# Every fourth subtraction of streamed weights computed by GpSimd

## The chip, the cores and the metric

One Trainium2 chip, all 8 cores. Each core runs the same program on its own 64 of the 512 tokens and streams all weights from HBM for itself. The metric is the device time of the slowest core in microseconds. A core has five engines with a queue each: TensorE (PE), VectorE (DVE), ScalarE (ACT), GpSimd (POOL) and SyncE (SP), which issues nearly all DMAs here. They wait for each other on semaphores.

## What is computed

One block of a diffusion backbone in float32, with D_MODEL 2048, 512 tokens and 256 context tokens. The core of the reference:

```python
def _mixer(u, rows, h0_f, h0_b, w_in, ...):
    xa, ya, xb, xc, gl = jnp.split(u @ w_in, [I_YA, I_XB, I_XC, I_G], axis=-1)
    h_f, h_b = _bidir_rglru(xa, ...)                       # convolution, gates, two scans
    lru_out = ((h_f + h_b).astype(u.dtype) * jax.nn.gelu(ya)) @ w_lru_out
    pool_out = _multiscale_pool(xb, rows, w_pool, pool_scale)
    four_out = _fourier_mix(xc, w_fourier)
    g_lru, g_pool, g_four = jnp.split(jax.nn.sigmoid(gl + b_gate), N_BRANCHES, axis=-1)
    merged = g_lru * lru_out + g_pool * pool_out + g_four * four_out
    return merged @ w_out, h_f, h_b
...
        mod = silu_c @ w_ada[l] + b_ada[l]
        sh1, sc1, g1, sh2, sc2, g2 = jnp.split(mod[:, None, :], N_ADA, axis=-1)
...
        x = x + g1 * mix
        x = x + g2 * _swiglu(_modulate(_rms_norm(x, norm2_g[l]), sh2, sc2), w_ffn_in[l], w_ffn_out[l])
    return _rms_norm(x, norm_f_g)
```

## The kernel before, in words

**Weights as a stream.** The weights come in 368 entries, in the order of the list `ORDER`: 128 x 2048 float32 (1 MiB) for most, 128 x 512 for 52 small ones. SP issues one DMA for each entry (L611, L608 for the small ones) into one of six slots of the buffer `w_raw`; late in the program five more slots (`late_raw`) come free. Before a DMA, SP waits until what last lay in the slot has been used.

**Units, high and low halves.** TensorE multiplies in the type float32r, so a weight is split into a rounded high half and the rest. An entry is split into units of 1024 columns (a small entry is one unit of 512); there are 482, counted through the whole program by `u`. ScalarE writes the high half of unit `u` into one of four places of `w_hi` (L826, semaphore `hi_done`) after waiting for the unit four before to be used (`unit_used`). VectorE subtracts it from the raw weights and writes the low half over them (L1052, `lo_done`; `w_lo` and `late_lo` are the names of the same memory in the other type). TensorE waits for `lo_done` (L664 for panels, L689 for wide entries), multiplies by both halves (L671 and L672, or L698 to L701) and counts up `unit_used`. All three go through the units in the same order.

**Entries without units.** Some panel entries are multiplied as plain float32 (`native`, L659). 64 entries `ada_v` are multiplied and summed by VectorE alone (L1062, one instruction over 2048 columns with the row `c_row`).

**Stages.** (1) 32 entries of panels `ada` (8 of them native) for the first modulation, with the input's norms beside them; (2) a mixing stage of 164 entries, in which `wide` entries (all tokens), panels and `ada_v` alternate by the string `MIX`, and VectorE also does the convolutions (L1167, L1169), the scans (L1178 to L1187), the sum of both directions (L1193 to L1198); (3) 24 entries of panels `gate_lru` and `lru` and 16 of `out`; (4) after the second norm 88 entries of `ff_gate` and `ff_up` and 44 of `down`, in which VectorE has little but subtractions.

**What sets the order.** The function `plan()` simulates costs on the host (`T_LOW` 1.14 for a subtraction of 1024 columns, `T_VEC` 2.2 for an `ada_v`) and places the other tasks (scans, splits, evacuations) between the entries on each engine. GpSimd has no work in the kernel.

Of the kernel before, what the change touches and what calls it, by code (L numbers as in the profile page):

```python
# [19 lines left out]
F32 = mybir.dt.float32  # L20
F32R = mybir.dt.float32r
ALU = mybir.AluOpType
# [30 lines left out]
HI_RING = 4  # L53
# [67 lines left out]
def native(entry):  # L121

    return entry in MIX_NATIVE or (entry[0] == "panel" and entry[2] in NATIVE.get(PANELS[entry[1]][0], ()))


def width(entry):

    if entry[0] == "wide" or (entry[0] == "panel" and PANELS[entry[1]][0] == "pool"):
        return SMALL
    return ENTRY  # L130


def units(entry):

    if entry[0] == "ada_v" or native(entry):
        return []
    w = min(UNIT, width(entry))
    return [(a, w) for a in range(0, width(entry), w)]


def stream_order():


    vec = [("ada_v", a, t) for a in ADA_V for t in range(KT)]
    wide = [("wide", g, q) for g in range(GROUPS + HEADS) for q in range(4)]
    mixer = entries_of(MIXER)
    mixed = [{"v": vec, "w": wide}.get(kind, mixer).pop(0) for kind in MIX]
    assert not vec and not wide and not mixer
    return entries_of(ADA) + mixed + entries_of(TAIL + OUT + FFN + DOWN)
# [8 lines left out]
ORDER = stream_order()  # L158


UNITS_BEFORE, NATIVE_BEFORE, VEC_BEFORE = {}, {}, {}
# [235 lines left out]
    return UNITS_BEFORE[entry] + len(units(entry))  # L397


class Chain:  # L400


# [9 lines left out]
def build(nc, stream, small, gate_weights, x_all_in, x_own_in, prm_in, c_row_in, const_in, out):  # L412
    with ExitStack() as stack:
# [11 lines left out]
        def new(name, shape, dt=F32):  # L425
            return place(name, region(4 * int(np.prod(shape))), shape, dt)
# [5 lines left out]
        w_hi = new("w_hi", [HI_RING, UNIT], F32R)  # L432
# [101 lines left out]
        def sem(name):  # L534
            return stack.enter_context(nc.semaphore(name))
# [4 lines left out]
        x_landed = [sem(f"x_landed{s}") for s in range(4)]  # L540
        gate_w_landed, out_stored = sem("gate_w_landed"), sem("out_stored")
        act_chain, dve_chain = sem("act_chain"), sem("dve_chain")
        hi_done, lo_done, unit_used = sem("hi_done"), sem("lo_done"), sem("unit_used")
        native_used, ada_v_done, res_landed, normed = sem("native_used"), sem("ada_v_done"), sem("res_landed"), sem("normed")
        c_hi, c_ready = sem("c_hi"), sem("c_ready")
        filled, cvec_ready, nabs_ready, z_ready = sem("filled"), sem("cvec_ready"), sem("nabs_ready"), sem("z_ready")
# [19 lines left out]
        def has_landed(eng, entry):  # L566
            slot, count, _ = SLOT[entry]
            eng.wait_ge(landed[slot], 16 * count)

        def columns(part, entry, first, n):  # L570

            here = SLOT[entry][0][0]
            if here < RING * ENTRY:
                return (w_raw, w_lo)[part][:, here + first:here + first + n]
            return late[here // ENTRY - RING][part][:, first:first + n]

        def raw(entry, first, n):
            return columns(0, entry, first, n)

        def lows(entry, first, n):  # L580
            return columns(1, entry, first, n)

        block = stack.enter_context(nc.Block())
# [40 lines left out]
        def _(pe):  # L624
            def stationary(p, k):

                what, j, _ = PANELS[p]
                if what == "ada":
                    return c_parts[:, k, :], (c_ready, 1)
                if what in ("xb", "ya", "gate_pool", "gate_four", "gate_lru"):  # L630
                    return u2[:, k, :], (own_lo, 1)
                if what == "pool":
                    return pooled2[:, j, :], (pooled_lo, 1)
                if what == "four":
                    return four2[:, k, :], (four_lo, GROUPS)
                if what == "lru":
                    return lru2[:, k, :], (lru_lo, HEADS)
                if what == "out":
                    return merged2[:, k, :], (merged_lo, k // PT + 1)
                if what in ("ff_gate", "ff_up"):  # L640
                    return v2[:, k, :], (v_lo, k // PT + 1)
                return h2[:, k, :], (hid_lo, k // PT + 1)

            def panel(entry):
                _, p, c = entry
                what, j, n = PANELS[p]
                last_k = {"pool": 1, "four": GROUPS, "lru": HEADS, "down": HT}.get(what, KT) - 1
                if c == 0 and p >= 2:

                    pe.wait_ge(evacuated, p - 1)  # L650
                if native(entry):
                    has_landed(pe, entry)
                    for i in range(KC):
                        k = c * KC + i
                        rows, ready = stationary(p, k)
                        if k == 0:

                            pe.wait_ge(*ready)
                        ins = pe.matmul(bank[:, p % 2, :], rows.bitcast(F32), raw(entry, i * PW, PW), start=k == 0, stop=k == last_k)  # L659
                    ins.then_inc(native_used, 1)  # L660
                u = UNITS_BEFORE[entry]
                for first, w in units(entry):

                    pe.wait_ge(lo_done, u + 1)  # L664
                    for i in range(w // PW):
                        k = c * KC + first // PW + i
                        rows, ready = stationary(p, k)
                        if i == 0:

                            pe.wait_ge(*ready)  # L670
                        pe.matmul(bank[:, p % 2, :], rows, w_hi[:, u % HI_RING, i * PW:i * PW + PW], start=k == 0, stop=False)  # L671
                        ins = pe.matmul(bank[:, p % 2, :], rows, lows(entry, first + i * PW, PW),  # L672
                                        start=False, stop=k == last_k)
                    ins.then_inc(unit_used, 1)
                    u += 1

            def wide(entry):

                _, g, q = entry
                u = UNITS_BEFORE[entry]  # L680
                if q == 0 and g == 0:

                    pe.wait_ge(c_row_ready, 1)
                if q == 0 and g:

                    pe.wait_ge(wide_out, min(g, GROUPS))
                    if g > GROUPS:
                        pe.wait_ge(conv_done, g - GROUPS)
                pe.wait_ge(lo_done, u + 1)  # L689
                for i in range(4):  # L690
                    k = 4 * q + i

                    pe.wait_ge(u_lo_done, k + 1)
                    high = w_hi[:, u % HI_RING, i * P:i * P + P]
                    low = lows(entry, i * P, P)
                    parts = [(4, 0, T)] if g < GROUPS else [(4, 0, T), (5, T, TALL)]
                    for b, a, z in parts:
                        pe.matmul(bank[:, b, 0:z - a], high, u_hi[:, k, a:z], start=k == 0, stop=False)  # L698
                        pe.matmul(bank[:, b, 0:z - a], high, u_lo[:, k, a:z], start=False, stop=False)  # L699
                    for b, a, z in parts:  # L700
                        ins = pe.matmul(bank[:, b, 0:z - a], low, u_hi[:, k, a:z], start=False, stop=k == KT - 1)  # L701
                ins.then_inc(unit_used, 1)
# [93 lines left out]
            for s, (entry, tasks, _, _) in enumerate(STEPS):  # L796
                if s == SQUARE_STEP:
                    squares_sums()
                if s == SPREAD_STEP:
                    spread_c_row()  # L800
                if s in EARLY:
                    for t in tasks:
                        task(*t)
                if entry:
                    if entry[0] == "wide":
                        wide(entry)
                    elif entry[0] == "panel":
                        panel(entry)
                if s not in EARLY:
                    for t in tasks:  # L810
                        task(*t)
# [232 lines left out]
        def _(dve):  # L1044
            link = Chain(dve, dve_chain).link

            def low(entry):

                u = UNITS_BEFORE[entry]
                for first, w in units(entry):  # L1050
                    dve.wait_ge(hi_done, u + 1)
                    dve.tensor_tensor(lows(entry, first, w), raw(entry, first, w),  # L1052
                                      w_hi[:, u % HI_RING, 0:w].bitcast(F32), ALU.subtract).then_inc(lo_done, 1)
                    u += 1

            def ada_v(entry):

# [265 lines left out]
            for s, (entry, _, _, tasks) in enumerate(STEPS):  # L1323
# [14 lines left out]
                for t in tasks:  # L1338
                    task(*t)


# [1 line left out]
def shape_tables(core):  # L1343
# [94 lines left out]
```

## Time and profile before

| | us |
|---|---|
| three runs: median | 1121.56 |
| lowest and highest | 1120.76 and 1123.54 |
| profiled execution: span of the slowest core (core 5) | 1114.4 |
| span of the quickest core (core 4) | 1102.9 |

Of the profiled execution the record holds the spans alone, from a core's first instruction to its last; a run's time is the whole execution on the device, and the median of the three runs lies 7.2 us above the longest span. The page of the profile gives busy times by engine, the span in 40 slices, the DMA queues and the chain of work that ended last; further views of the same trace give busy times in chosen stretches, groups of instructions by line and shape, and the timeline. An engine's idle time is put down to what released it. Matmul spans overlap, so that TensorE's busy time is higher than its work.

### The profile page before, as it was taken

Reading aid. Unit: us, or ns where it says so; the run is one execution under the profiler, and the core shown is the slowest. Engines: PE = TensorE matmul, PEld = TensorE weight load, DVE = VectorE, ACT = ScalarE, POOL = GpSimd, SP = SyncE. Lnnn points to the kernel's source line nnn. Section 1 sums busy time; section 2 is a strip of 40 time slices with the busy share of each in tenths; the row PEclk is TensorE's granted clock in tenths of the full one; section 3 lists DMA queues with packets and bytes.
Section 4 is the critical chain, followed back from the end, with each engine's and each line's share of the span. In section 5 each row is a group of like instructions: output and inputs, shape, how many; then the busy total and the mean of one; then the engine's idle time right before and its main releaser. Section 6 shows DMA issues by size and latency. Waiting matters only on the chain.

```text
span 1114.4 us, 11229 instructions; the slowest of 8 cores (1102.9 to 1114.4 us)
## 1 busy us (share of the span) xinstructions
PE 960.6 (86%) x3896; PEld 660.5 (59%) x3896; DVE 900.1 (81%) x1011; ACT 718.0 (64%) x903; POOL 0.2 (0%) x4
## 2 busy tenths in 40 slices
PE   5999889989889998989988788799998877877786
PEld 3665547767667766656765566566565555545554
DVE  2487798868889989899887797688998777787886
ACT  5565474333557745687488776587887777766665
POOL 0000000000000000000000000000000000000000
PEclk9999989989899998999899898799999999999998
DMA  9999999999998797999899999899999999999994
GB/s 285 334 294 345 344 321 328 340 337 322 330 296 275 265 293 258 315 308 335 297 301 349 345 336 345 314 296 344 346 337 344 342 344 340 340 348 337 343 341 179
DMA packets 55784, 356.41 MB, mean 320 GB/s; under 512 B 6193, under 2 KB 6449, under 8 KB 14769
## 3 DMA queue, kind: packets, MB, share of 16 engines
q1 hardware_dynamic: 54578, 353.61, 93.4%
q10 hardware_dynamic: 1152, 2.10, 0.6%
q8 instruction: 32, 0.52, 0.2%
q14 instruction: 22, 0.18, 0.1%
HBM read 355.16 MB, written 0.52 MB: 319 GB/s over the span
## 4 chain that ended last, share of the span: by engine, by line
PE 34%; DMA 32%; DVE 21%; ACT 8%; issue 5%; SPq 0%; DVEq 0%; ACTq 0%
DMA w_raw<-in_stream 28%; PE bank L671 8%; DVE w_lo L1052 7%; PE bank L672 6%; PE bank L659 5%; ACT w_hi L826 4%; DVE w_raw L1062 3%; PE bank L698 3%; DMA late_raw<-in_stream 3%; PE bank L699 2%; PE bank L701 2%; DVE late_lo L1052 2%; PE bank L779 1%; PE bank L712 1%; PE bank L747 1%
## 5 line engine op out<-in xcount | busy, mean ns | idle before, releaser
L826 ACT ACTIVATE w_hi<-w_raw 128x1024 fp32r<-128x1024 f32 (+1 forms) x336 | 317.2, 985 | 244.5 <-DMA w_raw<-in_stream 166.6
L1052 DVE TENSOR_TENSOR w_lo<-w_raw,w_hi 128x1024 fp32r<-128x1024 f32 (+1 forms) x336 | 368.8, 1138 | 116.4 <-ACT w_hi L826 115.6
L1052 DVE TENSOR_TENSOR late_lo<-late_raw,w_hi 128x1024 fp32r<-128x1024 f32 x146 | 171.9, 1221 | 39.4 <-ACT w_hi L826 38.9
L671 PE MATMUL bank<-w_hi,v 128*128 128x512 f32 x352 | 157.3, 447 | 36.1 <-DVE w_lo L1052 12.2
L826 ACT ACTIVATE w_hi<-late_raw 128x1024 fp32r<-128x1024 f32 x146 | 146.4, 1052 | 38.9 <-DMA late_raw<-in_stream 34.6
L1062 DVE SCALAR_TENSOR_TENSOR w_raw<-w_raw,c_row 128x2048 f32<-128x2048 f32 x64 | 145.6, 2285 | 18.8 <-DMA w_raw<-in_stream 18.8
L698 PE MATMUL bank<-u_hi,w_hi 128*128 128x512 f32 x320 | 120.5, 377 | 21.0 <-DVE w_lo L1052 13.3
L671 PEld LDWEIGHTS bank<-w_hi,v 128*128 128x128 f32 x352 | 67.2, 191 | 101.5 <-DVE w_lo L1052 37.6
L699 PE MATMUL bank<-u_lo,w_hi 128*128 128x512 f32 x320 | 109.1, 357 | 0.0
L659 PE MATMUL bank<-w_raw,u 128*128 128x512 f32 x208 | 96.0, 609 | 7.2 <-DVE u L1285 5.4
L671 PE MATMUL bank<-w_hi,h 128*128 128x512 f32 x176 | 78.5, 446 | 26.2 <-DVE w_lo L1052 14.9
L701 PE MATMUL bank<-u_hi,w_lo 128*128 128x512 f32 x320 | 93.0, 356 | 0.0
L698 PEld LDWEIGHTS bank<-u_hi,w_hi 128*128 128x128 f32 x320 | 62.8, 196 | 41.3 <-issue 15.9
L672 PE MATMUL bank<-w_lo,v 128*128 128x512 f32 x192 | 75.9, 395 | 0.0
L671 PE MATMUL bank<-w_hi,u 128*128 128x512 f32 x132 | 60.0, 455 | 18.1 <-DVE w_lo L1052 7.3
L712 PEld LDWEIGHTS bank<-const,turned 128*128 128x128 f32 x520 | 68.3, 193 | 10.7 <-issue 5.8
L659 PEld LDWEIGHTS bank<-w_raw,u 128*128 128x128 f32 x208 | 39.8, 195 | 50.0 <-issue 47.0
L699 PEld LDWEIGHTS bank<-u_lo,w_hi 128*128 128x128 f32 x320 | 62.9, 197 | 10.2 <-issue 1.4
L671 PEld LDWEIGHTS bank<-w_hi,h 128*128 128x128 f32 x176 | 33.6, 191 | 59.7 <-DVE w_lo L1052 29.5
L712 PE MATMUL bank<-const,turned 128*128 128x64 f32 x520 | 65.6, 269 | 2.2 <-issue 2.2
L672 PE MATMUL bank<-late_lo,v 128*128 128x512 f32 x160 | 65.0, 406 | 0.0
L844 ACT ACTIVATE turned<-bank 128x512 f32<-128x512 f32 x65 | 38.3, 592 | 32.0 <-PE bank L672 31.3
(193 smaller groups left out, 1317.2 us busy)
## 6 DMA issues: line engine op xcount, KB each, us to landing
w_raw<-in_stream SPq DMA_DIRECT2D x242, 1024.0 KB, 12.7
late_raw<-in_stream SPq DMA_DIRECT2D x74, 1024.0 KB, 25.8
w_raw<-in_small SPq DMA_DIRECT2D x52, 256.0 KB, 9.4
x_all<-in_x_all SPq DMA_DIRECT2D x4, 1536.0 KB, 19.2
gate_w<-in_gate_weights ACTq DMA_DIRECT2D x8, 256.0 KB, 7.6
own_f<-in_x_own SPq DMA_DIRECT2D x1, 512.0 KB, 26.1
x_res<-in_x_own SPq DMA_DIRECT2D x1, 512.0 KB, 13.4
out<-result SPq DMA_DIRECT2D x2, 256.0 KB, 2.1
```

The source lines that it names most:

```text
L659: ins = pe.matmul(bank[:, p % 2, :], rows.bitcast(F32), raw(entry, i * PW, PW), start=k == 0, stop=k == last_k)
L671: pe.matmul(bank[:, p % 2, :], rows, w_hi[:, u % HI_RING, i * PW:i * PW + PW], start=k == 0, stop=False)
L672: ins = pe.matmul(bank[:, p % 2, :], rows, lows(entry, first + i * PW, PW), start=False, stop=k == last_k)
L698: pe.matmul(bank[:, b, 0:z - a], high, u_hi[:, k, a:z], start=k == 0, stop=False)
L699: pe.matmul(bank[:, b, 0:z - a], high, u_lo[:, k, a:z], start=False, stop=False)
L701: ins = pe.matmul(bank[:, b, 0:z - a], low, u_hi[:, k, a:z], start=False, stop=k == KT - 1)
L712: ins = pe.matmul(cols[:, t, :], turned[:, p % 2, t * P:t * P + P], pair, start=True, stop=True)
L747: pe.matmul(bank[:, 6 + g, :], weights, xcv(h)[:, 0:T], start=True, stop=True)
L826: act.activation(w_hi[:, u % HI_RING, 0:w], raw(entry, first, w), ACT.Copy).then_inc(hi_done, 1)
L844: act.activation(turned[:, p % 2, :], bank[:, p % 2, :], ACT.Copy).then_inc(evacuated, 1)
L1052: dve.tensor_tensor(lows(entry, first, w), raw(entry, first, w), w_hi[:, u % HI_RING, 0:w].bitcast(F32), ALU.subtract).then_inc(lo_done, 1)
L1062: dve.scalar_tensor_tensor(src, src, 1.0, c_row[:, :], ALU.mult, ALU.mult, accum_out=mod2[:, a - G1, t:t + 1]).then_inc(ada_v_done, 1)
```

## The change

Units whose number leaves 3 by 4 (`by_pool(u)`) get their low half from GpSimd, the others as before from VectorE. GpSimd's queue is a plain list of these subtractions in the order of the stream, each waiting for `hi_done` of its unit and counting up a semaphore of its own, `lo_pool`. TensorE waits for unit `u` on the one semaphore or the other, with the count of that engine's units so far (`lows_by`). The plan and its costs stay as they are.

```diff
+def by_pool(u):
+    return u % 4 == 3
+
+def lows_by(pool, u):
+    return (u + 1) // 4 if pool else u + 1 - (u + 1) // 4
...
-                    pe.wait_ge(lo_done, u + 1)
+                    pe.wait_ge(lo_pool if by_pool(u) else lo_done, lows_by(by_pool(u), u))
...
             def low(entry):
-                u = UNITS_BEFORE[entry]
-                for first, w in units(entry):
-                    dve.wait_ge(hi_done, u + 1)
-                    dve.tensor_tensor(lows(entry, first, w), raw(entry, first, w),
-                                      w_hi[:, u % HI_RING, 0:w].bitcast(F32), ALU.subtract).then_inc(lo_done, 1)
-                    u += 1
+                for u, (first, w) in enumerate(units(entry), UNITS_BEFORE[entry]):
+                    if not by_pool(u):
+                        dve.wait_ge(hi_done, u + 1)
+                        dve.tensor_tensor(lows(entry, first, w), raw(entry, first, w),
+                                          w_hi[:, u % HI_RING, 0:w].bitcast(F32), ALU.subtract).then_inc(lo_done, 1)
...
+        @block.gpsimd
+        def _(pool):
+            for entry in ORDER:
+                for u, (first, w) in enumerate(units(entry), UNITS_BEFORE[entry]):
+                    if by_pool(u):
+                        pool.wait_ge(hi_done, u + 1)
+                        pool.tensor_tensor(lows(entry, first, w), raw(entry, first, w),
+                                           w_hi[:, u % HI_RING, 0:w].bitcast(F32), ALU.subtract).then_inc(lo_pool, 1)
```

The change lengthens the file, so that lines behind it move: the subtraction on VectorE is L1062 after it, the one on GpSimd L1356, the convolution L1176 and L1178, the scans L1187 to L1196.

The rows below are VectorE's instructions in the mixing stage, before the change: a convolution's last steps (`const` holds its result), the two subtractions of an entry, the split of a branch's result (`lru`), a vector panel (`ada_v`), a small entry's subtraction and a scan's first steps.

```order
L1169 SCALAR_TENSOR_TENSOR const<-bank,prm,const 128x511
L1169 SCALAR_TENSOR_TENSOR const<-bank,prm,const 128x255
L1052 TENSOR_TENSOR w_lo<-w_raw,w_hi 128x1024 x2
L1273 TENSOR_TENSOR lru_100<-lru_f,lru_100 128x64
L1062 SCALAR_TENSOR_TENSOR w_raw,mod_113<-w_raw,c_row 128x2048
L1052 TENSOR_TENSOR w_lo<-w_raw,w_hi 128x512
L1178 SCALAR_TENSOR_TENSOR lb<-lb,xcv_even 128x768
```

And the same place of VectorE's queue after it:

```order
L1178 SCALAR_TENSOR_TENSOR const<-bank,prm,const 128x511
L1178 SCALAR_TENSOR_TENSOR const<-bank,prm,const 128x255
L1062 TENSOR_TENSOR w_lo<-w_raw,w_hi 128x1024
L1282 TENSOR_TENSOR lru_100<-lru_f,lru_100 128x64
L1071 SCALAR_TENSOR_TENSOR w_raw,mod_113<-w_raw,c_row 128x2048
L1062 TENSOR_TENSOR w_lo<-w_raw,w_hi 128x512
L1187 SCALAR_TENSOR_TENSOR lb<-lb,xcv_even 128x768
```

One subtraction of the pair has left; the rest stands in the same order.

In the last stage, around the first use of a pair of `ff_gate` and `ff_up` (`hid_f`), VectorE had before the change, always in pairs:

```order
L1052 TENSOR_TENSOR late_lo_93<-late_raw_92,w_hi 128x1024 x2
L1052 TENSOR_TENSOR w_lo<-w_raw,w_hi 128x1024 x2
L1052 TENSOR_TENSOR late_lo_95<-late_raw_94,w_hi 128x1024 x2
L1052 TENSOR_TENSOR w_lo<-w_raw,w_hi 128x1024 x2
L1113 TENSOR_TENSOR hid_f<-silu_f,bank 128x256
L1052 TENSOR_TENSOR w_lo<-w_raw,w_hi 128x1024 x2
L1134 TENSOR_TENSOR h_66<-hid_f,h_66 128x4x64
```

After it VectorE has there:

```order
L1062 TENSOR_TENSOR late_lo_93<-late_raw_92,w_hi 128x1024
L1062 TENSOR_TENSOR w_lo<-w_raw,w_hi 128x1024 x2
L1062 TENSOR_TENSOR late_lo_95<-late_raw_94,w_hi 128x1024
L1062 TENSOR_TENSOR w_lo<-w_raw,w_hi 128x1024 x2
L1122 TENSOR_TENSOR hid_f<-silu_f,bank 128x256
L1062 TENSOR_TENSOR w_lo<-w_raw,w_hi 128x1024
L1143 TENSOR_TENSOR h_66<-hid_f,h_66 128x4x64
```

And GpSimd's queue, which had none of it:

```order
L1356 TENSOR_TENSOR w_lo<-w_raw,w_hi 128x1024 x2
L1356 TENSOR_TENSOR late_lo_93<-late_raw_92,w_hi 128x1024
L1356 TENSOR_TENSOR late_lo_95<-late_raw_94,w_hi 128x1024
L1356 TENSOR_TENSOR w_lo<-w_raw,w_hi 128x1024
L1356 TENSOR_TENSOR late_lo_89<-late_raw_88,w_hi 128x1024
```

In every second entry the second unit has moved to GpSimd.

## Rows read from the trace of the kernel before

**Rows 1.** The page: span, busy time by engine, DMA share in 40 slices.
```profile
span 1114.4 us, 11229 instructions; the slowest of 8 cores (1102.9 to 1114.4 us)
...
PE 960.6 (86%) x3896; PEld 660.5 (59%) x3896; DVE 900.1 (81%) x1011; ACT 718.0 (64%) x903; POOL 0.2 (0%) x4
...
DMA  9999999999998797999899999899999999999994
```

**Rows 2.** Busy time by stage: stretch, its length, each engine's, granted clock, DMA share, GB/s.
```profile
0.00:168.00 168.00, 144.03 (x483) 86.53 (x484) 111.64 (x140) 95.52 (x116) 0.20 (x4) 0.95 0.97 321
...
280.00:600.00 320.00, 292.28 (x1249) 209.78 (x1249) 284.04 (x342) 208.42 (x291) 0.00 (x0) 0.95 0.89 299
600.00:720.00 120.00, 94.67 (x399) 70.27 (x397) 93.75 (x114) 85.93 (x117) 0.00 (x0) 0.90 0.99 347
720.00:756.00 36.00, 33.05 (x119) 22.48 (x120) 31.41 (x35) 29.35 (x35) 0.00 (x0) 0.87 0.83 269
756.00:840.00 84.00, 79.60 (x327) 51.49 (x325) 77.13 (x73) 69.84 (x81) 0.00 (x0) 1.00 1.00 342
840.00:1100.00 260.00, 208.00 (x824) 133.89 (x823) 208.32 (x199) 182.16 (x200) 0.00 (x0) 0.99 0.99 342
1100.00:1114.40 14.40, 7.27 (x32) 5.05 (x32) 6.52 (x11) 4.82 (x7) 0.00 (x0) 0.79 0.10 36
```

**Rows 3.** Timeline near 1001 us: start, duration, engine, instruction [idle before, releaser].
```profile
1000.99 2.01 ACT L826 ACTIVATE w_hi<-w_raw 128x1024 fp32r<-128x1024 f32 x2 [0.83 <-DMA w_raw<-in_stream]
...
1002.09 2.36 DVE L1052 TENSOR_TENSOR w_lo<-w_raw,w_hi 128x1024 fp32r<-128x1024 f32 x2 [0.48 <-ACT w_hi L826]
...
1003.80 2.01 ACT L826 ACTIVATE w_hi<-late_raw 128x1024 fp32r<-128x1024 f32 x2 [0.79 <-DMA late_raw<-in_stream]
```

**Rows 4.** The page: the chain that ended last, by engine.
```profile
PE 34%; DMA 32%; DVE 21%; ACT 8%; issue 5%; SPq 0%; DVEq 0%; ACTq 0%
```

**Rows 5.** VectorE by line and shape: count | busy, mean ns | idle before, releaser.
```profile
L1052 DVE TENSOR_TENSOR w_lo<-w_raw,w_hi 128x1024 fp32r<-128x1024 f32 x284 | 334.2, 1221 | 107.3 <-ACT w_hi L826 106.6
L1052 DVE TENSOR_TENSOR late_lo<-late_raw,w_hi 128x1024 fp32r<-128x1024 f32 x146 | 171.9, 1221 | 39.4 <-ACT w_hi L826 38.9
L1062 DVE SCALAR_TENSOR_TENSOR w_raw<-w_raw,c_row 128x2048 f32<-128x2048 f32 x64 | 145.6, 2285 | 18.8 <-DMA w_raw<-in_stream 18.8
L1052 DVE TENSOR_TENSOR w_lo<-w_raw,w_hi 128x512 fp32r<-128x512 f32 x52 | 34.8, 685 | 9.1 <-ACT w_hi L826 9.0
L1187 DVE TENSOR_TENSOR_SCAN lb<-la,lb 128x512 f32<-128x512 f32 x16 | 20.6, 1284 | 0.6
```

**Rows 6.** The page: DMA issues, KB each, us from issue to landing.
```profile
w_raw<-in_stream SPq DMA_DIRECT2D x242, 1024.0 KB, 12.7
```

**Rows 7.** VectorE by line and shape, from 720 us to the end.
```profile
L1052 DVE TENSOR_TENSOR w_lo<-w_raw,w_hi 128x1024 fp32r<-128x1024 f32 x144 | 169.2, 1221 | 31.4 <-ACT w_hi L826 30.8
L1052 DVE TENSOR_TENSOR late_lo<-late_raw,w_hi 128x1024 fp32r<-128x1024 f32 x118 | 138.9, 1221 | 31.5 <-ACT w_hi L826 31.2
```

**Rows 8.** VectorE's timeline in the stretch where it is fullest.
```profile
779.64 4.63 DVE L1052 TENSOR_TENSOR late_lo<-late_raw,w_hi 128x1024 fp32r<-128x1024 f32 x4 [0.55 <-ACT w_hi L826]
784.19 2.35 DVE L1052 TENSOR_TENSOR w_lo<-w_raw,w_hi 128x1024 fp32r<-128x1024 f32 x2
```

**Rows 9.** Timeline of the mixing stage, 489 to 499 us.
```profile
489.96 0.95 DVE L1178 SCALAR_TENSOR_TENSOR lb<-lb,xcv_even 128x768 f32<-128x768 f32 x1
...
492.45 0.66 ACT L826 ACTIVATE w_hi<-w_raw 128x512 fp32r<-128x512 f32 x1
...
493.53 1.28 DVE L1187 TENSOR_TENSOR_SCAN lb<-la,lb 128x512 f32<-128x512 f32 x1
...
496.30 1.06 DVE L1196 TENSOR_REDUCE lt<-lb 128x64 f32<-128x512 f32 x1
...
497.54 0.69 DVE L1052 TENSOR_TENSOR w_lo<-w_raw,w_hi 128x512 fp32r<-128x512 f32 x1
...
498.28 0.50 PE L698 MATMUL bank<-u_hi,w_hi 128*128 128x512 f32 x1 [1.10 <-DVE w_lo L1052]
```

More of the change, by code:

```diff
@@ L542, in build @@
         act_chain, dve_chain = sem("act_chain"), sem("dve_chain")
-        hi_done, lo_done, unit_used = sem("hi_done"), sem("lo_done"), sem("unit_used")
+        hi_done, lo_done, lo_pool, unit_used = sem("hi_done"), sem("lo_done"), sem("lo_pool"), sem("unit_used")
         native_used, ada_v_done, res_landed, normed = sem("native_used"), sem("ada_v_done"), sem("res_landed"), sem("normed")
@@ L688, in wide @@
                         pe.wait_ge(conv_done, g - GROUPS)
-                pe.wait_ge(lo_done, u + 1)
+                pe.wait_ge(lo_pool if by_pool(u) else lo_done, lows_by(by_pool(u), u))
                 for i in range(4):
```

## The prediction

> **What bounds the kernel now.** I read the page first for the shares [rows 1]: TensorE is busy for 86% of the span, VectorE for 81%, ScalarE for 64%, GpSimd for nothing, and the DMA engines show 9 tenths or more in nearly every slice. Nothing can be taken from such averages, so the second view is the table by stage [rows 2], which gives three kinds of stage.
>
> - **0 to 168 us and 840 to 1100 us are the transfers' own.** The DMA share is 0.97 and 0.99, VectorE is at 111.6 of 168 us and 208.3 of 260 us. The timeline at 1001 us shows the rhythm [rows 3]: ScalarE starts on an entry after waiting 0.79 to 0.83 us for its DMA, and VectorE's pair follows. A faster VectorE is worth nothing here.
> - **280 to 600 us is mixed.** The DMA share falls to 0.89, so the transfers stand idle for 0.11 x 320 = 35 us; VectorE is busy for 284.0 of 320 us (89%), TensorE for 292.3. This is where the mixers' scans, the vector panels and the streamed weights compete for VectorE, and the only place where relief for it can pay. The chain of waits over the whole run gives VectorE 21%, behind TensorE (34%) and DMA (32%) [rows 4].
> - **600 to 840 us**: around the second normalisation (720 to 756 us) the slots fill up and the DMA share falls to 0.83. Then compute drains them: in 756 to 840 us VectorE is busy 77.1 of 84 us (92%), though the transfers are at 1.00, so its speed there doesn't set the time as long as it stays ahead of them.
>
> **The change, part by part.** Every unit whose number leaves 3 by 4 goes to GpSimd: 120 of the 482. Counted over the stages: 12 in the modulation panels (to 168 us), 24 in the mixing stage (9 of 1024 columns and 15 of 512), 18 of 1024 in the tail and output panels (to 720 us), 66 of 1024 in the last stage. The plan of the other work isn't touched, nor the order of any queue of TensorE, ScalarE or SP; no DMA moves.
>
> *Removed from VectorE.* A subtraction takes 1.22 us for 1024 columns and 0.685 us for 512 [rows 5]: 12 x 1.22 = 14.6 us, 9 x 1.22 + 15 x 0.685 = 21.3 us, 18 x 1.22 = 22.0 us and 66 x 1.22 = 80.5 us in the four stages.
>
> *Added to GpSimd: the price.* No row shows GpSimd on such an instruction. The low end is VectorE's own 1.22 us. The high end is the slowest two-operand instruction in the trace for its columns, the scan with 1.284 us for 512 [rows 5], twice that or 2.57 us. I take an estimate of 2.285 us, what VectorE needs for 2048 columns with two operands, half its pace, which is nearer to the high end; for 512 columns likewise 1.22 us (ends 0.685 and 1.284). The Trainium skill, page "GPSIMD Engine Reference", section on elementwise work, gives 4497 ns for a float32 add of 2048 columns, which halves to an estimated 2.25 us: the sum below would be about 3 us smaller by it.
>
> *Added: two engines on one memory.* The question that decides is what VectorE does during GpSimd's instruction. Both would read two operands from SBUF. On VectorE the subtractions alone are 334.2 + 171.9 + 34.8 us, the products of the vector panels 145.6 us and the long scans 20.6 us, 707 of its 900 us, all with two SBUF operands [rows 1, 5]. If such reads shut each other out, hardly anything of VectorE's work can go on beside a GpSimd subtraction. I call f the share of GpSimd's busy time in which VectorE stands still. No row of this trace shows f, so its ends are 0 (they don't meet) and 1 (they take turns). I take f = 1: the instructions that meet are of one and the same form, so if they meet at all there is no part in which they don't. The Trainium skill, page "SBUF — State Buffer", section "Who interferes with whom", states it as a rule: a VectorE instruction with two SBUF inputs contends with a GpSimd instruction that reads SBUF, and the later one is held until the first has ended. No run here shows it yet; by that rule f is 1, and the sum is the one below.
>
> *The sum with f = 1.* VectorE loses what GpSimd takes, less what it was relieved of.
>
> 1. To 168 us: 12 x (2.285 - 1.22) = 12.8 us, beside 56 us in which VectorE is idle, and a transfer lands 12.7 us after its issue [rows 6] where the stream needs 3.3 us for each MiB at 321 GB/s, so about four stand in the queue and hide a late release. Without that cover it would be 12.8; I charge 2 us.
> 2. Mixing stage: 9 x 2.285 + 15 x 1.22 = 38.9 us taken, 21.3 us relieved, 17.6 us lost. VectorE is at 89% there and its rest are waits. I pass on 0.7: 12 us.
> 3. 600 to 720 us: 18 x 1.065 = 19.2 us. VectorE is at 93.8 of 120 us (78%), so half is passed on: 10 us. What is late at 720 us holds up the emptying of the full slots, so nothing behind it hides it.
> 4. 720 us to the end: 262 subtractions took 169.2 + 138.9 = 308.1 us there, 1.176 us each in a row [rows 7]; the rest of VectorE's work is 31.4 + 77.1 + 208.3 + 6.5 - 308.1 = 15.2 us [rows 2]. After the change: 198 x 1.176 + 15.2 = 248 us, and 66 x 2.285 = 151 us in which it stands: 399 us. It had 394 us, of which 8 us at the very end are idle behind the last landing, 386 us. Packed without a gap it is 13 us late; at the 92% of its fullest stretch it is 399 / 0.92 = 434, 48 us late. I take 18 us, near the lower end, since the gaps in the full stretch are waits of 0.55 us for ScalarE's high halves [rows 8], and GpSimd's turn fits into those.
>
> Together 42 us: the span goes from 1114.4 to about 1156 us, and the median of 1121.56 us, 7.2 us above that span, to **1163.5 us**. The ends at f = 1, each alone: 2.57 us for a long unit adds 0.285 us x (66 + 0.5 x 18 + 0.7 x 9) = 23 us, 1187; gaps as in the fullest stretch add 48 - 18 = 30 us, 1193; with 1.22 us nothing is lost that was not relieved, and only the 2 us of term 1 stay, 1123.
>
> *What waits behind the new wait.* TensorE takes the units in order and waits on the new semaphore for every fourth one; behind it in its queue stand the next units, which VectorE may long have done. A GpSimd unit is ready 1.06 us later even alone (2.285 less 1.22). In the last stage the eleven slots hide that. In the mixing stage something works the other way: VectorE came late to units because scans stood in front of them. At 492.45 us ScalarE makes a high half in 0.66 us, VectorE starts on it only at 497.54 us, and TensorE waits 1.10 us [rows 9]. GpSimd has nothing else to do and could have started 4.4 us earlier. That is the best case for this change.
>
> **The rivals.**
>
> *They don't meet (f = 0).* For it: nothing in the trace shows a collision. Then 21.3 us come off VectorE in the mixing stage; at 0.7 that is 15 us, of which TensorE gives back about half of the units' lateness (9 x 1.065 + 15 x 0.535 = 17.6 us, half is 9): 6 us gained. 600 to 720 us has the DMA share at 0.99 and the last stage at 0.99 to 1.00, so no more than 2 us follow there. Time **1113.5 us**, at best (no lateness) 1105. Against it: it needs both engines to read four streams at once at full pace.
>
> *They meet in part, and it comes out even.* In the mixing stage the loss equals the relief at f = 21.3 / 38.9 = 0.55, and in the last stage nothing is late until f = (386 - 248) / 151 = 0.91. At f = 0.55 the time is **1122 us**; at 0.75 it is 0.7 x 7.9 + 0.5 x 8.8 = 10 us more, 1132.
>
> *GpSimd is shut out for longer (slower still).* VectorE's queue in the mixing stage runs for long without a gap: from 489.96 to 497.54 us one instruction follows the other [rows 9]. If GpSimd gets in only where VectorE waits for something, a unit there may be 5 us late and not 1, and TensorE, ScalarE's ring of four high halves and the slots stand behind it: 24 x 5 us, half passed on, is 60 us in place of 12: **1211 us**. It decides where VectorE's runs are longer than one unit's turn. Against it: in the last stage VectorE waits for ScalarE or DMA after every second subtraction, so that there GpSimd always gets in.
>
> That the change does not do what it says can be ruled out: the rows of the new order show the 120 subtractions on GpSimd and each pair on VectorE with one missing.
>
> **How the numbers follow.** Taking turns (1140 to 1193 us): 0.57. Longer shut out (above 1193, where both ends of the sum's terms at once would lie too): 0.09. In part (1118 to 1140): 0.17, of which 0.10 lies within 0.3% of the time before (1118.2 to 1124.9), which is about what a measurement of this kernel can tell from no change, and 0.07 above. They don't meet (below 1118): 0.17, of which 0.02 lies within that bound. So faster 0.15, same 0.12, slower 0.73. The likeliest is 1163.5 us; the range from 1116 to 1193 leaves out 0.11 below and 0.09 above.
>
> **What would show it.** In the changed kernel's profile: GpSimd busy with 120 subtractions of a mean near 2.3 us for 1024 columns; VectorE's subtractions either at 1.22 us with gaps before them, or longer than before wherever GpSimd is at work (if their mean stays at 1.22 us and VectorE's busy time falls by 138 us to about 762 us without new gaps, f is near 0 and the forecast is wrong). TensorE should wait for GpSimd's subtraction in the chain of waits. In the last stage the DMA share should fall below 0.95, since VectorE and GpSimd in turn no longer stay ahead of the transfers; if it stays at 0.99 from 756 to 1100 us, term 4 was too high. VectorE's last scan, which closes the mixing stage, should come about 14 to 20 us later than before; if it comes earlier, the first rival holds.

## The result, and the profile after

The changed kernel takes 1164.62 us (median of 4 runs, 1163.63 to 1167.03) where the kernel before takes 1122.55: a ratio of 1.0379, with an interval of 1.0362 to 1.0396. The forecast was 1163.5 us. In some executions one die shows a lower granted clock and the time is some per cent longer; the comparisons leave those out, and one experiment below has only one run left by that.

The page of the changed kernel, on its slowest core (core 0): span, busy times, the slices of GpSimd and of the DMA, the chain, two groups of instructions and two of DMA issues.

```profile
span 1163.3 us, 11231 instructions; the slowest of 8 cores (1140.7 to 1163.3 us)
...
PE 965.4 (83%) x3896; PEld 678.4 (58%) x3896; DVE 908.7 (78%) x891; ACT 720.2 (62%) x903; POOL 304.1 (26%) x124
...
POOL 0132202111111010000122232243444434345443
...
DMA  9999999999898788999999898499999999999980
...
PE 37%; DVE 23%; ACT 13%; DMA 10%; POOL 9%; issue 7%; POOLq 0%; SPq 0%; DVEq 0%; ACTq 0%
...
w_raw<-in_stream SPq DMA_DIRECT2D x242, 1024.0 KB, 9.6
late_raw<-in_stream SPq DMA_DIRECT2D x74, 1024.0 KB, 8.0
```

Against [rows 1]: VectorE was relieved of 138 us of subtractions and yet is busy for 908.7 us, 9 more than the 900.1 of before. What it was spared came back. In the chain of work that ended last [rows 4] the DMA has fallen from 32% to 10% and GpSimd has come in with 9%. A transfer into `w_raw` now lands 9.6 us after its issue in place of 12.7 [rows 6].

The groups by line and shape say where VectorE's time came back, in the form of [rows 5].

```profile
L1356 POOL TENSOR_TENSOR w_lo<-w_raw,w_hi 128x1024 fp32r<-128x1024 f32 x68 | 179.4, 2638 | 467.1 <-ACT w_hi L836 467.1
L1356 POOL TENSOR_TENSOR late_lo<-late_raw,w_hi 128x1024 fp32r<-128x1024 f32 x37 | 100.3, 2710 | 160.6 <-ACT w_hi L836 160.6
L1356 POOL TENSOR_TENSOR w_lo<-w_raw,w_hi 128x512 fp32r<-128x512 f32 x15 | 24.2, 1613 | 217.7 <-ACT w_hi L836 217.7
...
L1062 DVE TENSOR_TENSOR w_lo<-w_raw,w_hi 128x1024 fp32r<-128x1024 f32 x216 | 319.5, 1511 | 126.3 <-ACT w_hi L836 126.1
L1062 DVE TENSOR_TENSOR late_lo<-late_raw,w_hi 128x1024 fp32r<-128x1024 f32 x109 | 160.9, 1504 | 55.2 <-ACT w_hi L836 55.2
```

A subtraction of 1024 columns on VectorE went from a mean of 1.22 us to 1.51 us, with the same work in it. The timeline shows what the mean is made of (start, duration, engine; three places of the changed kernel, one piece each).

```profile
501.61 1.37 POOL L1356 TENSOR_TENSOR w_lo<-w_raw,w_hi 128x512 fp32r<-128x512 f32 x1 [21.95 <-ACT w_hi L836]
501.95 2.10 DVE L1196 TENSOR_TENSOR_SCAN lb<-la,lb 128x512 f32<-128x512 f32 x1
...
794.09 1.21 DVE L1062 TENSOR_TENSOR late_lo<-late_raw,w_hi 128x1024 fp32r<-128x1024 f32 x1
...
794.39 3.15 POOL L1356 TENSOR_TENSOR late_lo<-late_raw,w_hi 128x1024 fp32r<-128x1024 f32 x1 [2.44 <-ACT w_hi L836]
...
1002.40 2.38 POOL L1356 TENSOR_TENSOR late_lo<-late_raw,w_hi 128x1024 fp32r<-128x1024 f32 x1 [2.42 <-ACT w_hi L836]
1002.45 3.41 DVE L1062 TENSOR_TENSOR late_lo<-late_raw,w_hi 128x1024 fp32r<-128x1024 f32 x1
...
1005.92 0.56 PE L681 MATMUL bank<-w_hi,v 128*128 128x512 f32 x1 [1.97 <-DVE late_lo L1062]
```

At 1002.40 us GpSimd starts first and ends at 1004.78. VectorE, started 0.05 us later, ends at 1005.86, 1.08 us after GpSimd: of its 3.41 us it stood beside GpSimd for 2.33 us, and the 1.08 us behind that are nearly a whole subtraction (1.22 us alone). At 794 us it is the other way: VectorE ends at 795.30, and GpSimd needs until 797.54, 2.24 us more, nearly its own length (2.37 us at the shortest). At 501.95 us it strikes a scan, which has nothing to do with the streamed weights: 2.10 us where it took 1.28 [rows 9]. So the one that starts later waits for the rest of the other's instruction. This holds beyond the three places: of 140 meetings of GpSimd's subtractions with VectorE's on this core with more than 0.2 us of the first one left, the later one is in 139 longer than the shortest of its shape by that rest, to within 0.15 us. The Trainium skill, page "SBUF — State Buffer", section "Who interferes with whom", states such a rule for a VectorE instruction with two inputs in SBUF and a GpSimd instruction that reads SBUF: whoever comes first holds the port, and the other is blocked. This trace agrees with it, in both orders.

By stage, as in [rows 2]:

```profile
280.00:600.00 320.00, 287.02 (x1244) 206.60 (x1244) 289.26 (x321) 203.09 (x285) 37.19 (x19) 0.97 0.91 298
...
840.00:1100.00 260.00, 205.44 (x812) 141.90 (x812) 206.57 (x152) 180.75 (x202) 112.70 (x42) 0.95 0.99 333
```

and, in steps of 10 us at the end:

```profile
1120.00:1130.00 10.00, 7.95 (x33) 5.36 (x34) 9.03 (x11) 6.63 (x9) 3.08 (x2) 1.00 0.87 364
1130.00:1140.00 10.00, 8.59 (x37) 5.67 (x36) 9.54 (x6) 7.40 (x9) 6.02 (x2) 1.00 0.00 2
```

The same steps of the kernel before, to its end at 1114.4 us:

```profile
1090.00:1100.00 10.00, 9.38 (x33) 5.44 (x33) 9.54 (x9) 8.04 (x8) 0.00 (x0) 1.00 0.72 303
1100.00:1110.00 10.00, 7.27 (x32) 5.05 (x32) 4.68 (x8) 4.82 (x7) 0.00 (x0) 0.92 0.00 0
```

The DMA share of 840 to 1100 us is still 0.99, at 333 GB/s in place of 342. But the stream now ends near 1130 us and the span at 1163.3: some 33 us of work lie behind the last landing, where it was 14 (1100 to 1114.4 us; the share of 0.10 that [rows 2] show there is the storing of the result). After the last entry has landed 13 subtractions of the two engines still start, where 2 did. Most slots hold landed weights that wait to be computed. Adding up the timeline of VectorE and GpSimd, overlaps counted once, one of the two is at work or held up by the other for 380 of the 404 us from 746 to 1150 us (94%); before, VectorE alone was for 317 of the 380 us from 720 to 1100 us (83%).

### The profile page after: what moved, and what is told of

It reads as the page before. It is cut to its first block, busy times and chain, and to the rows that moved or that the text cites. A ratio compares the mean times of both kernels' runs of the same rounds, so it can differ in the third digit from the quotient of the medians.

```text
span 1163.3 us, 11231 instructions; the slowest of 8 cores (1140.7 to 1163.3 us)
## 1 busy us (share of the span) xinstructions
PE 965.4 (83%) x3896; PEld 678.4 (58%) x3896; DVE 908.7 (78%) x891; ACT 720.2 (62%) x903; POOL 304.1 (26%) x124
## 4 chain that ended last, share of the span: by engine, by line
PE 37%; DVE 23%; ACT 13%; DMA 10%; POOL 9%; issue 7%; POOLq 0%; SPq 0%; DVEq 0%; ACTq 0%
PE bank L681 10%; DMA w_raw<-in_stream 10%; ACT w_hi L836 9%; PE bank L682 8%; DVE w_lo L1062 7%; POOL w_lo L1356 6%; PE bank L669 4%; POOL late_lo L1356 4%; DVE late_lo L1062 3%; PE bank L708 3%; PE bank L711 3%; PE bank L709 3%; DVE w_raw L1071 3%; PE bank L722 2%; PE bank L789 1%
## 5 line engine op out<-in xcount | busy, mean ns | idle before, releaser
L1062 DVE TENSOR_TENSOR w_lo<-w_raw,w_hi 128x1024 fp32r<-128x1024 f32 (+1 forms) x253 | 349.0, 1410 | 131.3 <-ACT w_hi L836 131.0
L1356 POOL TENSOR_TENSOR w_lo<-w_raw,w_hi 128x1024 fp32r<-128x1024 f32 (+1 forms) x83 | 203.6, 2453 | 684.8 <-ACT w_hi L836 684.8
L1062 DVE TENSOR_TENSOR late_lo<-late_raw,w_hi 128x1024 fp32r<-128x1024 f32 x109 | 160.9, 1504 | 55.2 <-ACT w_hi L836 55.2
L1356 POOL TENSOR_TENSOR late_lo<-late_raw,w_hi 128x1024 fp32r<-128x1024 f32 x37 | 100.3, 2710 | 160.6 <-ACT w_hi L836 160.6
L681 PEld LDWEIGHTS bank<-w_hi,v 128*128 128x128 f32 x352 | 71.7, 204 | 112.4 <-DVE w_lo L1062 25.5
L682 PE MATMUL bank<-w_lo,v 128*128 128x512 f32 x192 | 80.3, 418 | 0.0
L722 PE MATMUL bank<-const,turned 128*128 128x64 f32 x520 | 68.0, 276 | 2.2 <-issue 2.2
```

The costliest lines, as they stand in the source:

```text
L722: ins = pe.matmul(cols[:, t, :], turned[:, p % 2, t * P:t * P + P], pair, start=True, stop=True)
L1356: pool.tensor_tensor(lows(entry, first, w), raw(entry, first, w), w_hi[:, u % HI_RING, 0:w].bitcast(F32), ALU.subtract).then_inc(lo_pool, 1)
```

## The experiments

Theory 1: the two engines take turns, and the turns cost the time. Theory 2: a unit from GpSimd is ready later, and TensorE, which takes units in order, and the ring of four high halves pass that on. The ratios are against the kernel before on the same chip.

**The relief alone.** Nobody computes every fourth low half; TensorE multiplies by the high half a second time in its place.

```diff
-                    pe.wait_ge(lo_done, u + 1)
+                    pe.wait_ge(hi_done if by_pool(u) else lo_done, u + 1 if by_pool(u) else u + 1 - (u + 1) // 4)
...
-                        ins = pe.matmul(bank[:, p % 2, :], rows, lows(entry, first + i * PW, PW),
+                        ins = pe.matmul(bank[:, p % 2, :], rows, w_hi[:, u % HI_RING, i * PW:i * PW + PW] if by_pool(u) else lows(entry, first + i * PW, PW),
...
-                    dve.wait_ge(hi_done, u + 1)
+                    if not by_pool(u):
+                        dve.wait_ge(hi_done, u + 1)
```

> The relief alone: every fourth low half is computed by nobody. VectorE leaves it out, TensorE waits for ScalarE's high half there and multiplies by the high half a second time, so that its work stays the same and the output lacks a quarter of the low halves. GpSimd does nothing. Theory 1 (the two engines take turns, and that costs) and theory 2 (a unit from GpSimd is late, and that costs) both expect 1105 to 1118 us here, since neither cost is left. A third view, that VectorE's time does not set the end anywhere, expects 1119 to 1125 us; then the change had nothing to gain at all.

Measured: 0.9976 (0.9941 to 1.0012). VectorE's busy time falls to 776.6 us, and the time hardly moves. Both theories had expected 4 to 17 us less; it is about 3, and the interval reaches only just into that. The third view comes nearest: freeing a seventh of VectorE's time gains, by this run's interval, 0.6% at most.

**Relief and lateness without reading.** GpSimd fills the low half with zeros, twice in a row, so that a quarter of the low halves is zero.

```diff
-                        pool.tensor_tensor(lows(entry, first, w), raw(entry, first, w),
-                                           w_hi[:, u % HI_RING, 0:w].bitcast(F32), ALU.subtract).then_inc(lo_pool, 1)
+                        for i in range(1):
+                            steps += 1
+                            pool.memset(lows(entry, first, w).bitcast(F32), 0.0).then_inc(pool_step, 1)
+                            pool.wait_ge(pool_step, steps)
+                        pool.memset(lows(entry, first, w).bitcast(F32), 0.0).then_inc(lo_pool, 1)
```

> The changed kernel with GpSimd only writing: in place of its subtraction it fills the unit's low half with zeros twice, one after the other, and TensorE waits for the second as it waits for the subtraction (so a quarter of the low halves is zero). Relief and lateness stay, the reading of SBUF by GpSimd is gone. Theory 1 (taking turns): VectorE's subtractions are back at 1.22 us and the time is 1108 to 1125 us. Theory 2 (lateness, through TensorE's order and the ring of four high halves): if the two writes take about 2.4 us together, 1150 to 1165 us as the changed kernel, with VectorE's subtractions at 1.22 us all the same. Between the two: the shares of both.

Measured: 0.9942 (0.9891 to 0.9993). The lines of the groups, of this kernel:

```profile
L1359 POOL MEMSET w_lo<- 128x1024 f32 x68 | 64.8, 953 | 486.8 <-ACT w_hi L836 486.8
L1361 POOL MEMSET w_lo<- 128x1024 f32 x68 | 64.8, 952 | 3.9
...
L1062 DVE TENSOR_TENSOR w_lo<-w_raw,w_hi 128x1024 fp32r<-128x1024 f32 x216 | 257.2, 1221 | 179.6 <-ACT w_hi L836 179.5
```

GpSimd is busy for 216 us in all beside VectorE, VectorE's subtraction is back at 1.22 us, and the kernel is no slower than before. Theory 1 expected that. But a unit is ready after 1.9 us here, earlier than the 2.4 us of an undisturbed subtraction, so lateness had to be tested harder.

**Three fillings** (`range(2)` in the same edit).

> The changed kernel with three fillings with zeros in place of the subtraction, about 2.9 us together in place of 1.9 (a quarter of the low halves is zero, as with two). A unit of GpSimd's is now later than with the real subtraction (2.4 us alone). Theory 1 (the turns are the cost): still within 0.5% of the kernel before. Theory 2 (lateness): more than 1% above it, now that the lateness is as large as in the changed kernel.

Measured: 1.0078 (1.0040 to 1.0117), between what the theories expected (within 0.5%; more than 1%). One unit of GpSimd's, and VectorE's subtractions:

```profile
801.50 1.96 POOL L1359 MEMSET late_lo<- 128x1024 f32 x2 [4.45 <-ACT w_hi L836]
803.51 0.95 POOL L1361 MEMSET late_lo<- 128x1024 f32 x1
...
L1062 DVE TENSOR_TENSOR w_lo<-w_raw,w_hi 128x1024 fp32r<-128x1024 f32 x216 | 256.8, 1221 | 179.9 <-ACT w_hi L836 179.8
```

With 3.0 us for a unit and no turns, relief and lateness together cost 0.8%. In the changed kernel a unit takes 2.64 to 2.71 us in the mean with its waiting. So lateness is a part of the 3.8%, but by this kernel about 0.8 of it, or 1.2 at the upper end of the interval; the rest, some 3.0, is what comes with the reading, the turns.

**The turns alone.** The kernel before, with GpSimd multiplying a scratch tile in the last stage.

```diff
+        idle = place("idle", lru_at, [UNIT], F32, 16 * kb)
...
+                    if by_pool(u) and u >= LAST_STAGE:
+                        pool.wait_ge(hi_done, u + 1)
+                        pool.tensor_tensor(idle[:, :], idle[:, :], idle[:, :], ALU.mult).then_inc(idle_set, 1)
+                        steps += 1
+                        pool.wait_ge(idle_set, steps)
```

> The kernel before, whole, and beside it GpSimd multiplies a scratch tile of 1024 columns by itself at each of the 66 units of the last stage whose number leaves 3 by 4; nobody waits for it. No relief and no lateness, only two engines reading two operands each. Theory 1 (taking turns): 66 turns of about 2.4 us are 158 us that VectorE loses where it has work, in a stage that had 386 us for 326 us of work; at the half of each turn that fell into its work in the changed kernel 405 us, up to 484 us if all of it does: 1140 to 1220 us, and the mean of its subtractions of 1024 columns in that stage above 1.5 us. Theory 2 (lateness alone): 1119 to 1126 us, the mean at 1.22 us.

Measured: 1184.17 us, 1.0503 (1.0456 to 1.0551). The page's busy line and VectorE's groups from 720 us to the end:

```profile
PE 987.4 (84%) x3896; PEld 688.2 (58%) x3896; DVE 1004.3 (85%) x1011; ACT 720.1 (61%) x903; POOL 158.3 (13%) x71
```

```profile
L1059 DVE TENSOR_TENSOR w_lo<-w_raw,w_hi 128x1024 fp32r<-128x1024 f32 x144 | 228.4, 1637 | 11.1 <-ACT w_hi L833 10.8
L1059 DVE TENSOR_TENSOR late_lo<-late_raw,w_hi 128x1024 fp32r<-128x1024 f32 x118 | 187.0, 1632 | 11.7 <-ACT w_hi L833 11.4
```

Work on memory that nobody needs, for which nobody waits, makes the kernel 5% slower. VectorE's busy time rises by 104 us for 157 us of GpSimd's; a subtraction takes 1.64 us, and the idle time before it falls from 63 us [rows 7] to 23. VectorE is busy or held for 411 of the 435 us from 730 to 1165 us. Theory 2 alone falls: there is no lateness in this kernel.

**Writing alone.** The same, with `pool.memset(idle[:, :], 1.0)` twice in place of the multiplication.

> As the kernel with the scratch multiplication, but GpSimd fills the scratch tile with ones twice at each of the 66 units and reads nothing. If what excludes the two engines is the reading (theory 1): 1119 to 1126 us and VectorE's subtractions at 1.22 us. If any work of GpSimd on SBUF holds VectorE up (theory 3): 1130 us or more and subtractions above 1.3 us. Theory 2 (lateness) expects 1119 to 1126 us too.

Measured: 0.9974 (0.9939 to 1.0009), VectorE's subtraction at 1.22 us beside 126 us of GpSimd's fillings.

```profile
L1359 POOL MEMSET idle<- 128x1024 f32 x66 | 63.0, 954 | 267.2 <-ACT w_hi L833 267.2
...
L1059 DVE TENSOR_TENSOR late_lo<-late_raw,w_hi 128x1024 fp32r<-128x1024 f32 x146 | 171.8, 1220 | 47.1 <-ACT w_hi L833 46.9
```

It isn't GpSimd's being at work, and not its writing.

**One operand.** The same, with `pool.tensor_copy(idle[:, :], idle[:, :])`.

> As the scratch multiplication of the last stage, but GpSimd copies the scratch tile onto itself, one operand read in place of two. If reading as such excludes the two engines, VectorE loses 66 turns of the copy's length where it has work: with a copy of 1.0 to 1.3 us and two thirds of each turn paid, as in the multiplication (104 us of 157), 45 to 57 us more of VectorE's busy time, and the time 0.5% to 2% above the kernel before, since the stage had 60 us to spare; subtractions at 1.35 to 1.45 us in that stage. If only GpSimd's second operand collides: within 0.4% of the kernel before and 1.22 us.

Measured: 1.0042 (1.0007 to 1.0077). The groups, GpSimd's of the whole run and VectorE's from 720 us:

```profile
L1359 POOL COPY idle<-idle 128x1024 f32<-128x1024 f32 x66 | 99.2, 1503 | 297.2 <-ACT w_hi L833 297.1
```

```profile
L1059 DVE TENSOR_TENSOR w_lo<-w_raw,w_hi 128x1024 fp32r<-128x1024 f32 x144 | 197.6, 1424 | 11.1 <-ACT w_hi L833 11.1
```

A copy with one operand collides as well: the subtraction is at 1.42 us and VectorE's busy time 48 us higher. Reading one operand is enough. The time follows only by 0.4%; the idle time before the subtractions fell from 63 us to 23 here too, so that most of the 48 us went into time that VectorE had to spare.

**The change stage by stage.** `by_pool(u)` is true only for units from 218 on; from 48 to 145; from 146 to 217; up to 47.

```diff
-    return u % 4 == 3
+    return u % 4 == 3 and 218 <= u < 482
```

> The change in the last stage only (the 66 units from number 218 on). By the sum's term 4 this is 18 us of the 42, so the time is 1.4% to 2.1% above the kernel before (1138 to 1146 us where that takes 1122). If the time of the whole change came from the mixing stage instead, it would be within 0.5% of the kernel before.

Measured: 1.0122 (1.0049 to 1.0194), less than the 1.4% to 2.1% expected, though the interval reaches into them.

> The change in the mixing stage only (the 24 units from 48 to 145). By term 2 of the sum 12 us, so 0.8% to 1.4% above the kernel before (1131 to 1138 us where that takes 1122). The rival in which loss and relief come out even there expects within 0.3% of it. The best case for the change, a unit that GpSimd starts while VectorE is still at its scans, would show as a time below it.

Measured: 1.0044 (0.9990 to 1.0098), between the two expectations and not clear of zero. VectorE's busy time is 901.9 us, the same as before less 21.3 us of relief plus 23 us of waiting, for 47 us of GpSimd's. In VectorE's busy time loss and relief came out even.

> The change from 600 to 720 us only (the 18 units from 146 to 217, in the tail and output panels). By term 3 of the sum 10 us, so 0.7% to 1.1% above the kernel before. If the transfers, at a share of 0.99 in that stretch, hide it, within 0.3%. If the three parts that run one by one (this, the mixing stage, the last stage) add up to less than 3% while the whole change costs 3.8%, a delay in one stage makes the next one dearer.

Measured: 1.0135 (1.0066 to 1.0205), above the 0.7% to 1.1% expected; the interval holds them.

> The change in the modulation panels only (the 12 units up to number 47, to about 140 us). Term 1 of the sum charges 2 us, hidden for the rest by the queue of transfers: within 0.4% of the kernel before. If the stages' costs simply add up, what the whole change (3.8%) costs beyond the other three parts (0.44 + 1.35 + 1.22 = 3.0%) is this part's, 0.6% to 1.0%; if it is less, a delay in one stage makes another dearer.

Measured: 1128.33 us in the one run that can be compared, about as the kernel before beside it (median 1127.3); with one run that is inconclusive. The three parts with a ratio add up to 3.0% of the 3.8%, but each has an interval of half a per cent or more to both sides, so that the gap of 0.8 may be noise. Whether it is that, the start's, or comes from delays that make the next stage dearer stays open.

**Six high halves.** Two more places for them in the last stage.

```diff
+        hi5 = place("hi5", lru_at, [UNIT], F32R, 16 * kb)
+        hi6 = place("hi6", t_gate_at, [UNIT], F32R)
...
-                        act.wait_ge(unit_used, u - HI_RING + 1)
+                        act.wait_ge(unit_used, u - (6 if u >= RING6_FROM + 6 else HI_RING) + 1)
```

It was chosen for two lines of the changed kernel's waits (line waited, for what: us, times, longest); the first was 18.0 us before.

```profile
ACT w_hi L836 <- PE bank L682: 86.1, 76, 2.9
...
PE bank L681 <- POOL w_lo L1356: 31.5, 34, 1.1
```

> The changed kernel with six places for high halves in place of four in the last stage (from unit 220 on; the two more lie in memory that is free by then), so that ScalarE may run two units further ahead of TensorE. If the two engines' turns are the limit there (399 to 412 us of turns and work for 386 us), the time stays within 0.6% of the changed kernel's (3.2% to 4.4% above the kernel before). If a late unit costs through the ring of four, which made ScalarE wait 86 us for TensorE where it had waited 18, the last stage's 18 to 23 us come back: 1.6% to 2.4% above the kernel before.

Measured: 1.0457 (1.0395 to 1.0519); the control with six places and no work on GpSimd:

> The control for the ring of six: the kernel before with six places for high halves in the last stage and GpSimd without work. If the ring of six is harmless by itself, within 0.4% of the kernel before, and what the changed kernel with six lost (4.6% against 3.8%) is its own. If the longer ring costs something by itself, 0.5% to 1% above.

Measured: 0.9999 (0.9967 to 1.0031). ScalarE's wait for TensorE at this line falls from 86 us to 50, and yet neither forecast holds the 4.6%; the longer ring gives nothing back, so the ring of four isn't what holds the changed kernel. VectorE's busy time is 936.5 us with it, 28 more than with four, with the same work: VectorE is held up longer. Whether it is truly slower than the changed kernel is open, since the intervals touch.

## Why the prediction was right, and where not

- **The mechanism** was the step that decided: two engines that read their operands from SBUF take turns. The trace shows it in both orders, and the runs confirm it from three sides: turns alone cost 5.0%, the same change without GpSimd's reads costs 0.8% even when a unit is as late, and writing doesn't collide.
- **The price.** Forecast 2.285 us for 1024 columns; the shortest in `late_lo` took 2.37 us, the mean with waiting 2.64 to 2.71. For 512 columns 1.22 was taken; the shortest took 1.26 us, the mean with waiting 1.61. Somewhat low. The scan of 512 that gave the high end wasn't the slowest for its columns: a scan of 256 took 0.691 us before the change.
- **f = 1, read as a loss.** This step was mis-sized. The sum let VectorE lose the whole of each turn. It lost 908.7 - (900.1 - 138.4) = 147 us for 304 us of GpSimd's time, 0.48; for the rest it had nothing to do, had work that doesn't collide, or had gone first (GpSimd's instructions are 39 us longer in sum than at the shortest of their shapes). That two subtractions never truly work side by side was right, that each turn is VectorE's loss was not. By the prediction's own break-even points, 0.55 in the mixing stage and 0.91 in the last one, a share of 0.48 would have cost nothing, and the kernel lost 42 us. Those points set relief against loss as if both were worth the same. The runs show otherwise: the relief alone was worth 0.24%, while what comes with the turns cost some 3.0%. VectorE's net loss was 9 us, 147 less 138, and the kernel's 42.
- **Term 1, to 168 us:** 2 us forecast; the one run, 1 us above the kernel before, leaves it open.
- **Term 2, mixing stage:** 12 us forecast, 0.44% or about 5 us measured, not clear of zero. VectorE lost 2 us net there in place of 17.6, as the rival "it comes out even", with its point at f = 0.55, has it: f was mis-sized here, and the share of 0.7 can't be read from it.
- **Term 3, 600 to 720 us:** 10 us forecast, 1.35% or about 15 us measured.
- **Term 4, last stage:** 18 us forecast, 1.22% or about 14 us measured alone. In the whole change the stage, from the first product of `v` to the end on core 5, took 1158.9 - 741.5 = 417.4 us where it had 394.0: 23 us more. Its picture, work and turns filling the stage, fits: 94% of it.
- **Where it came late.** On core 5 the last scan starts at 638.8 us in place of 626.1, 13 us later (14 to 20 forecast), and the last stage 21 us later (24 from terms 1 to 3).
- **A sign that failed:** the DMA share was to fall below 0.95 in the last stage, and at 0.99 term 4 was to be too high. It stayed at 0.99. The stage alone (14 us for 18) agrees with that, the 23 us in the whole change don't, so the share was no good sign: about 8 transfers were under way before (25.8 us to landing for `late_raw`, an estimated 3.1 us for each MiB at 342 GB/s), some 2 or 3 after (8.0 us at 333), and these keep the share at 0.99. The delay shows in the time to landing and in the work behind the last one.
- **The gain that wasn't there.** The rival without a collision was priced at 8 us; the relief alone gave 0.24% and relief with writes 0.58%, 3 to 7 us. That VectorE's share of 81% was worth little could be read from [rows 2 to 4].
- **GpSimd shut out for longer:** this rival failed. GpSimd's longest subtraction took 3.88 us, and all 120 together waited 39 us.
- **Left open: the clock.** Core 5's mean granted clock is 0.954 in the profile before and 0.942 in the one after. In the experiments' executions of the kernel before, a slowest core at 0.95 to 0.96 had a span of 1114 to 1119 us, one at 0.93 to 0.94 of 1122 to 1130. So some 10 us between two profiles can go with the clock, as cause or as effect; no run separates that. The profiles' longest spans differ by 49 us, the medians of the times by 42, so that the differences by stage on core 5 above are rather too large.

The total came within 2 us, but that is luck: the terms were off to both sides, and VectorE lost half of what the sum charged, while each microsecond of that loss cost the kernel more than the sum had it.

## What to carry to other kernels

Moving elementwise work from VectorE to GpSimd adds no second engine where VectorE's instructions read two operands from SBUF and GpSimd reads there too: the pair had one turn at a time, and GpSimd's turn was twice as long (2.37 us for 1.22). Before moving work, leave it out for a trial: if the kernel is hardly faster without it, as here, moving it has little to win. A DMA share near 1 doesn't say that the transfers set the time; look at the time to landing and at the work behind the last one.

## Not expected

- A GpSimd copy with a single SBUF operand holds VectorE's subtraction up (1.42 us in place of 1.22), while GpSimd's fillings (0.95 us for 1024 columns) go on beside it for 216 us and leave it at 1.22.
- VectorE's share of busy time stayed at 78 to 81% through a change that took 15% of its work away; waiting for GpSimd is counted as busy. The mean of one instruction tells it.
- The convolution's steps, which read one operand from a bank of PSUM and one from SBUF, aren't held up. Here six of them run on through the start of a GpSimd subtraction that takes its shortest time, and their means are 749 ns (511 columns) and 474 ns (255) as before.

```profile
476.11 3.49 DVE L1178 SCALAR_TENSOR_TENSOR const<-bank,prm,const 128x510 f32<-128x510 f32 x6
477.30 2.36 POOL L1356 TENSOR_TENSOR w_lo<-w_raw,w_hi 128x1024 fp32r<-128x1024 f32 x1 [21.56 <-ACT w_hi L836]
```
